# Stage regions of on-chip memory that begin at a multiple of 128 bytes

### What does this kernel compute?

```python
for layer in range(2):                         # first stack
    hn = _rmsnorm(h, norm_mix[layer])
    if layer == 0:
        h = h + _stick_breaking(*split(hn @ w_qkv_a)) @ w_o_a
    else:
        kv = _rmsnorm(h, norm_kv) @ w_kv       # dilated attention, keys and values
        h = h + _dilated_attention(_rope(hn @ w_q_b), kv_blocks) @ w_o_b
    h = h + _swiglu(_rmsnorm(h, norm_ffn[layer]), w_gate, w_up, w_down)
h = _rmsnorm(h, norm_final)
for layer in range(2):                         # second stack
    mix = hgrn2_mixer(h, ...) if layer == 0 else swa_sink_mixer(h, ...)
    h = layer_norm(ALPHA * h + mix, ...)
    h = layer_norm(ALPHA * h + conv_ffn(h, ...), ...)    # 1024 -> 2 x 2816 -> 1024
```

### What was edited?

The address at which the region of the stages begins is rounded up to a multiple of 128 bytes instead of 32, and every tile in it takes a multiple of 64 bytes instead of 32. No instruction is added or removed.

```diff
-        base = nc.sbuf_base + (-nc.sbuf_base) % 32
+        base = nc.sbuf_base + (-nc.sbuf_base) % 128
         room = nc.sbuf_usable_end - base
...
                 t = nc.alloc_sbuf_tensor_at(f"{self.stage}_{name}", shape, dt, offset=base + self.at)
-                self.at += n + (-n) % 32
+                self.at += n + (-n) % 64
                 return t
```

### What does the profiler show before the change?

How to read it: one execution, slowest core, us unless ns; L and a number is a source line. 1 busy time by engine, 2 the same in 40 slices (tenths; PEclk the granted TensorE clock), 3 DMA queues, 4 the chain that set the end, 5 groups by cost and what they waited for, 6 DMA issues and landing times.

```text
span 2566.9 us, 31485 instructions
## 1 busy us (share of the span) xinstructions
PE 2483.7 (97%) x11738; PEld 2030.4 (79%) x11738; DVE 1438.2 (56%) x2298; ACT 917.5 (36%) x1318; POOL 180.5 (7%) x190
## 2 busy tenths in 40 slices
PE   7999999999899999999999998999999999999997
PEld 5777888888677788888878886788888887788886
DVE  6765655523767465552266665666642654666634
ACT  5443422212655442222233332433322564533312
POOL 0000000000000000000020000000030462000031
PEclk9999999999999999999999999999999999999999
DMA  4121332223121233322321111233223312223232
GB/s 142 50 66 61 95 97 93 89 98 99 50 66 58 66 99 98 98 89 84 98 87 61 65 65 61 89 97 98 90 90 99 132 43 82 90 92 97 82 115 83
DMA packets 60792, 218.95 MB, mean 85 GB/s; under 512 B 6773, under 2 KB 7061, under 8 KB 60576
## 3 DMA queue, kind: packets, MB, share of 16 engines
q1 hardware_dynamic: 58608, 208.74, 25.3%
q0 software_dynamic: 2064, 8.97, 1.0%
q10 hardware_dynamic: 32, 0.02, 0.0%
HBM read 215.59 MB, written 2.12 MB: 85 GB/s over the span
## 4 chain that ended last, share of the span: by engine, by line
PE 89%; DVE 6%; ACT 4%; issue 1%; POOL 0%; DMA 0%; DVEq 0%; ACTq 0%
PE ps L254 27%; PE ps L256 26%; PE ps L255 26%; PE ps L1779 2%; PE ps L1004 2%; PE ps L979 1%; ACT dilated_swap L1099 1%; PE ps L990 1%; PE ps L1373 1%; DVE wl L248 1%; DVE rstd L484 1%; ACT wh L240 0%; PE ps L1362 0%; PE ps L1803 0%; ACT window_p L1460 0%
## 5 line engine op out<-in xcount | busy, mean ns | idle before, releaser
L254 PE MATMUL ps<-xh,wh 128*128 128x512 f32 x2000 | 800.7, 400 | 24.6 <-DVE xl L460 8.9
L256 PE MATMUL ps<-xh,wl 128*128 128x512 f32 x2000 | 783.7, 392 | 0.0
L255 PE MATMUL ps<-xl,wh 128*128 128x512 f32 x2000 | 782.9, 391 | 0.0
L248 DVE TENSOR_TENSOR wl<-raw,wh 128x1024 fp32r<-128x1024 f32 x332 | 410.0, 1236 | 221.1 <-ACT wh L240 220.8
L240 ACT ACTIVATE wh<-raw 128x1024 fp32r<-128x1024 f32 x332 | 349.3, 1054 | 516.3 <-PE ps L256 499.9
L254 PEld LDWEIGHTS ps<-xh,wh 128*128 128x128 f32 x2000 | 378.7, 189 | 107.8 <-issue 11.2
L256 PEld LDWEIGHTS ps<-xh,wl 128*128 128x128 f32 x2000 | 378.0, 189 | 80.5
L255 PEld LDWEIGHTS ps<-xl,wh 128*128 128x128 f32 x2000 | 379.0, 189 | 77.3 <-issue 2.4
L254 PE MATMUL ps<-wh,up_ah 128*128 128x512 f32 x528 | 209.5, 397 | 0.0
L256 PE MATMUL ps<-wh,up_al 128*128 128x512 f32 x528 | 209.3, 396 | 0.0
L255 PE MATMUL ps<-wl,up_ah 128*128 128x512 f32 x528 | 209.3, 396 | 0.0
(11 more groups left out here) (273 smaller groups left out, 3243.9 us busy)
## 6 DMA issues: line engine op xcount, KB each, us to landing
raw<-weights SPq DMA_DIRECT2D x388, 512.0 KB, 3.5
cst<-rows_d POOLq DMA_DIRECT2D x9, 512.0 KB, 4.8
hT<-x_t SPq DMA_DIRECT2D x8, 256.0 KB, 6.8
hgrn_mask<-levels POOLq DMA_DIRECT2D x1, 2048.0 KB, 8.0
window_bias<-bias_rows POOLq DMA_DIRECT2D x1, 2048.0 KB, 10.2
out_t<-hT SPq DMA_DIRECT2D x8, 256.0 KB, 2.2
cst<-consts SPq DMA_DIRECT2D x1, 832.0 KB, 9.3
cvt<-conv SPq DMA_DIRECT2D x1, 176.0 KB, 9.3
```

Of the source, the lines that this page charges most:

```text
L248: dve.tensor_tensor(wl[slot][:, :], raw[slot][:, :], wh[slot][:, :].bitcast(F32), ALU.subtract).then_inc(lo_done, 1)
L254: pe.matmul(out, w_hi, m_hi, start=first, stop=False, **kw)
L255: pe.matmul(out, w_hi, m_lo, start=False, stop=False, **kw)
L256: return pe.matmul(out, w_lo, m_hi, start=False, stop=last, **kw)
```

### How fast was the old version?

| | before |
|---|---|
| median of 3 runs | 2570.66 us (2570.43 to 2571.86) |
| the profiled execution's own time | 2568.67 us |
| its span in the profile | 2566.9 us |
| mean granted TensorE clock | 0.991 |
| TensorE busy | 2483.7 us, 97% of the span |
| VectorE busy | 1438.2 us, 56% |
| ScalarE busy | 917.5 us, 36% |
| GpSimd busy | 180.5 us, 7% |
| DMA | 218.95 MB, mean 85 GB/s |

### Did it help?

The kernel needs nearly the same time, 0.2% less.

| | before | after |
|---|---|---|
| median | 2570.57 us, 14 runs (2567.87 to 2572.89) | 2565.61 us, 14 runs (2561.43 to 2569.10) |
| ratio, 95% interval | | 0.998 (0.9972 to 0.9988) |
| the profiled execution's own time, span | 2568.67, 2566.9 us | 2564.27, 2562.5 us |
| mean granted TensorE clock | 0.991 | 0.990 |

The account below looks back on a forecast made before the run. TensorE was taken to bound the kernel; 16.9 us from the down stages and 7.8 us from x2 and output projections gave 2570.7 - 24.7 = 2546 us, in a range of 2534 to 2569 us.

Parts of the forecast that it names:

- TensorE bounds the kernel, and its pace in the down and output stages sets the time.: Whole kernel: TensorE is 89% of the chain that ended last; in down and output stages ScalarE and VectorE wait for it.
- The same loop is slower over region tiles than over shared ones, and only the moving operand's address differs.: Projections: 226.5 ns a matmul over xh or xl, 233.3 ns over dilated_x2h and x2l, with the same code and weight buffers.
- The region starts 32 bytes past a multiple of 64, and the moved start aligns its large tiles.: Stages' region: vec, small and norms leave three times 32 bytes over; large tiles inside are multiples of 64.
- The slower pace is one more piece of 64 bytes, read because a row begins off a multiple of 64.: 512-column matmuls touching the region: 7 ns more, about 16 columns or 64 bytes of a row, blamed on misaligned row starts.
- The sum, 3264 matmuls at 6.8 to 8.0 ns, 24.7 us.: Down stages, 2112 matmuls x 8.0 ns, 16.9 us; x2 and output projections, 1152 x 6.8 ns, 7.8 us.
- The strongest way to no gain: Regions' place in memory sets the pace, or the region already begins at a multiple of 64; time stays 2570.7 us.
- the 0.19 for no difference: Whole kernel: the chance given to a time within 0.2% of before, beside 0.78 for faster and 0.03 for slower.

### Why was the prediction wrong in its size and its cause?

The forecast was 24.7 us less; the kernel became 5 us faster, from 2570.57 to 2565.61 us. The main cause of the measured outcome: the pace of TensorE's 512-column matmuls depends on whether the addresses of the moving and the stationary operand agree mod 256 (leave the same remainder when divided by 256), and the change did not make them agree. The weights lie at 128 mod 256. The change moved the stages' region from 224 to 0, from one disagreeing remainder to another. Most of the stages that read the region therefore still took 232.3 to 233.3 ns a matmul; with the region put at 128 mod 256, like the weights, they took 226.7 to 227.5 ns. The window mixer's output projection came to agree by chance, because two 64-byte tiles stand before its operands, and went from 233.2 to 227.4 ns. That gave 1.0 us, the down stages' step from 234.3 to 232.4 ns gave 3.0 us, and together these are most of the 4.6 us of pace between the two traces and of the 5 us between the medians. Why the down stages gained 1.9 ns between two disagreeing positions is not shown: the operands' difference (96, then 128 bytes) and the region's alignment (off a multiple of 64, then on it) changed together, and no run separates them.

Point by point:

- *TensorE bounds the kernel, and its pace in the down and output stages sets the time.* Right. With the region's start at 128 mod 512, which brought the down stages to 226.7 ns, the kernel took 2551.71 us, 0.7% less than before.
- *The same loop is slower over region tiles than over shared ones, and only the moving operand's address differs.* Right, and the best step of the prediction: with the region at 128 mod 256 the projection over `x2h` and `x2l` went from 233.3 to 227.5 ns, the pace of the projections of `xh`. What was left out is that the stationary operand's address matters as well.
- *The region starts 32 bytes past a multiple of 64, and the moved start aligns its large tiles.* Right by the allocation: byte 118240 before, 118272 after.
- *The slower pace is one more piece of 64 bytes, read because a row begins off a multiple of 64.* **This step failed.** It was a reading of a single difference, 7 ns or about 16 columns at the clock of 2.4 GHz, that two explanations fitted. With every large operand 32 bytes past a multiple of 64, and all but the window mixer's at 160 mod 256, projections and down stages ran at 226.7 to 227.5 ns, and the kernel took 2550.78 us. With every one on a multiple of 128 but the two operands 128 bytes apart, which is the changed kernel, the projection over `x2h` and `x2l` was still at 232.8 ns. In place of alignment, agreement of the two operands mod 256 sets the pace.
- *The sum, 3264 matmuls at 6.8 to 8.0 ns, 24.7 us.* The size is about right for a cure that the change isn't. One term was somewhat high: the 528 matmuls of the first down stage, priced from the last one's 234.5 ns, ran at 233.4 ns before. Moving the start to 128 mod 512 brought 21.5 us of pace between the traces, with the window's 192 matmuls still slow; 3.9 us of that were lost again near stretches of lower granted clock (mean clock 0.988 against 0.991), and the medians differ by 17.4 us. The changed kernel's own start brought 4.6 us of pace. Its 2565.61 us lie inside the stated range, 2534 to 2569 us, only because the range reached nearly to no gain; a misaligned row is not what kept these stages slow.
- *The strongest way to no gain: the slower pace comes from where the regions lie, not from the start's remainder.* Nearest to what was measured, but "where" is relative: with 128 bytes put before all buffers, so that the weights lie at 0 mod 256, and the region there too, the kernel took 2551.15 us; the changed kernel with its region at the same 0 but the weights at 128 took 2565.61 us. It had its share in the 0.19 for no difference and deserved more, since no row tied the 7 ns to a remainder mod 64.
- *The small tiles' rounding* was not priced. With it alone the ratio to before was 0.9997 (0.9987 to 1.0007), and no stage's pace changed.

The Trainium skill, page "SBUF — State Buffer", section "A bandwidth-pool intuition that's wrong (but worth ruling out)", says that TensorE's weight loads have a second, independent read port beside that of the moving operand. The runs here do not bear out full independence: the same two streams took 227 or 233 ns a matmul by the difference of their addresses alone. Where inside the chip they meet, no run here shows; whether it is the load of the next weights beside the running matmul was not tried apart.

### What carries over to other kernels?

Where a long stream of matmuls is TensorE-bound, compare the spacing of starts between stages that run the same loop over different buffers. If it differs, look at the two operands' addresses mod 256 together, and place the moving and the stationary tiles at the same remainder. Here that is one line, and worth 0.7%, where plain alignment to 128 bytes was worth 0.2%. Before pricing an alignment change, look for a stage that already has the wanted alignment, and check that the stages which are fast and slow differ in that and in nothing else.

### What did the runs show of the hardware?

- Back-to-back float32r matmuls of 512 columns start 226.7 to 227.5 ns apart at a granted clock of 1.0 (2.4 GHz) when the operands agree mod 256, and 232.3 to 234.3 ns apart at differences of 32 (the window's output projection before the change), 96 and 128 bytes. Agreement mod 128 alone is not enough: 232.3 to 233.3 ns.
- The difference has a sign: with the moving operand 64 bytes ahead of the stationary 228.9 to 229.3 ns, with it 64 behind 233.3 ns.
- The remainder itself does not matter: with moving and stationary operands all at 0, all at 128 or all at 160 mod 256, down stages ran at 226.7 ns.
- The busy times of VectorE and ScalarE did not react to 64-byte alignment of their tiles: 1438.2 and 917.5 us before, 1438.9 and 917.6 after; and with regions that agree with the weights 1440.4 and 917.6 us on a multiple of 128, 1440.7 and 918.0 us with nearly everything 32 bytes past a multiple of 64.
